# First MLP of a two-layer backbone block: VectorE's modulation steps regrouped in blocks 1 to 4, and one GpSimd sum moved in block 7

### What does this kernel compute?

```python
def modulate(x, g, shift, scale):
    return rms_norm(x, g) * (1.0 + scale) + shift

def squared_relu_mlp(h, w_in, w_out):
    return jnp.square(jax.nn.relu(h @ w_in)) @ w_out

ml = jnp.split((c_act @ w_mod[i] + b_mod[i])[:, None, :], 6, axis=-1)
mc = jnp.split(cc_act @ w_mod[i] + b_mod[i], 6, axis=-1)
...
xl = xl + ml[5] * squared_relu_mlp(modulate(xl, norm_mlp_g[i], ml[3], ml[4]), w_mlp_in[i], w_mlp_out[i])
xc = xc + mc[5] * squared_relu_mlp(modulate(xc, norm_mlp_g[i], mc[3], mc[4]), w_mlp_in[i], w_mlp_out[i])
```

### What was edited?

Three things. In blocks 1 to 4 only two of the eight modulation steps stand ahead of the first `joined` instead of four; steps 2 and 3 stand where 4 and 5 stood, steps 4 and 5 follow the addition of tile 0, and steps 6 and 7 (with the split behind the eighth) that of tile 1, where one step each stood. In blocks 2 to 4 VectorE waits for the low part of the fourth product's weights before its first step. In block 7 GpSimd makes the sum for the fourth product's weights ahead of the low part of the third product's, not behind it.

```diff
+HELD = (1, 2, 3, 4)
...
                     summed(a11, w_sum, a11, ALU.subtract)
                     low(w + 1, 4)
-                    low(w + 2, 4)
+                    if b < 7:
+                        low(w + 2, 4)
                     raw_here(2)
                     pool.wait_ge(w_sums, n + 3)
                     pool.wait_ge(lo_made, w + 2)
                     summed(w_sum, a12, a11, ALU.subtract)
+                    if b == 7:
+                        low(w + 2, 4)
                     for j in range(3, 11 if b < 6 else 7):
                         low(w + j, 4)
...
-                    early = 4 if b < 5 else 6
+                    early = 6 if b > 4 else 2 if b in HELD else 4
+                    if 1 < b and b in HELD:
+                        dve.wait_ge(lo_made, M0 + block_first(b) + 4)
                     steps(c, range(early))
                     joined(1, 3, 0)
                     steps(c, range(early, early + 1))
...
                         for m in range(8):
                             add_tile(b, m)
                             if m < 2:
-                                steps(c, range(6 + m, 7 + m))
+                                steps(c, range(4 + 2 * m, 6 + 2 * m) if b in HELD else range(6 + m, 7 + m))
                             if m == 4:
                                 extract_late(c, 0)
```

### Where does the old version spend its time?

One profiled execution on the slowest core, in us unless ns is written; L12 is line 12 of the kernel. 1 busy time (PEld: TensorE's weight loads), 2 busy tenths in 40 slices (PEclk: granted clock), 3 DMA queues, 4 the chain that ended last, 5 costly groups with the idle time before them and its releaser, 6 DMA issues.

```text
span 1601.4 us, 24062 instructions
## 1 busy us (share of the span) xinstructions
PE 1574.1 (98%) x9272; PEld 1410.1 (88%) x9272; DVE 884.1 (55%) x1360; ACT 607.0 (38%) x1013; POOL 900.5 (56%) x1103
## 2 busy tenths in 40 slices
PE   8999999999999999999999999999999999999998
PEld 5889988988999999999998888878889878888887
DVE  5696357256674555646566746049965753232234
ACT  4422466336343252441542411258853412222222
POOL 2543565335877768767762657344415855555562
PEclk9999999999999999999999999999999999999999
DMA  9473212212042242232352222110003332323221
GB/s 363 184 285 136 93 41 100 81 52 93 16 156 80 79 149 72 96 132 85 134 176 80 93 79 92 66 43 1 2 14 132 130 121 93 105 92 100 83 93 53
DMA packets 50349, 163.15 MB, mean 102 GB/s; under 512 B 6337, under 2 KB 8769, under 8 KB 46657
## 3 DMA queue, kind: packets, MB, share of 16 engines
q1 hardware_dynamic: 50240, 161.68, 29.4%
HBM read 158.78 MB, written 2.10 MB: 100 GB/s over the span
## 4 chain that ended last, share of the span: by engine, by line
PE 83%; DVE 7%; POOL 3%; issue 3%; ACT 2%; DMA 1%; SPq 0%; POOLq 0%; DVEq 0%; ACTq 0%
PE ps L2109 23%; PE ps L2110 23%; PE ps L2111 23%; PE ps L2748 3%; PE ps L2710 2%; PE ps L2737 1%; PE ps L2615 1%; DVE mod_acc L1450 1%; POOL w_lo L745 1%; PE ps L2603 1%; PE ps L2643 1%; POOL raw L771 1%; PE ps L2427 1%; POOL w_sum L771 1%; DMA mod_big<-w_mod_dram 1%
## 5 line engine op out<-in xcount | busy, mean ns | idle before, releaser
L745 POOL TENSOR_TENSOR w_lo<-raw,w_hi 128x256 fp32r<-128x256 f32 x776 | 634.0, 850 | 479.9 <-ACT w_hi L951 350.4
L2109 PE MATMUL ps<-h,w_hi 128*128 128x512 f32 (+2 forms) x1016 | 358.0, 352 | 6.5 <-POOL w_lo L745 2.3
L2110 PE MATMUL ps<-h,w_lo 128*128 128x512 f32 (+2 forms) x1016 | 355.4, 350 | 0.0
L2111 PE MATMUL ps<-h,w_hi 128*128 128x512 f32 (+2 forms) x1016 | 355.4, 350 | 0.0
L2109 PEld LDWEIGHTS ps<-h,w_hi 128*128 128x128 f32 x1016 | 192.5, 189 | 31.5 <-issue 5.8
L2111 PEld LDWEIGHTS ps<-h,w_hi 128*128 128x128 f32 x1016 | 192.2, 189 | 16.9
L2110 PEld LDWEIGHTS ps<-h,w_lo 128*128 128x128 f32 x1016 | 192.5, 189 | 16.4
L1671 DVE SCALAR_TENSOR_TENSOR xl<-ps,mods,xl 128x384 f32<-128x384 f32 (+2 forms) x144 | 73.0, 539 | 209.4 <-PE ps L2111 208.2
L951 ACT ACTIVATE w_hi<-raw 128x1024 fp32r<-128x1024 f32 x120 | 126.5, 1054 | 113.9 <-PE ps L2111 106.9
L2109 PE MATMUL ps<-hidl,w_hi 128*128 128x384 f32 (+2 forms) x448 | 151.5, 338 | 2.0 <-DVE hidl L1712 1.5
L2110 PE MATMUL ps<-hidh,w_lo 128*128 128x384 f32 (+2 forms) x448 | 150.5, 336 | 0.0
(11 more groups left out here) (301 smaller groups left out, 3165.5 us busy)
## 6 DMA issues: line engine op xcount, KB each, us to landing
raw<-units_dram SPq DMA_DIRECT2D x187, 512.0 KB, 3.4
mod_ring<-w_mod_dram SPq DMA_DIRECT2D x96, 256.0 KB, 4.1
mod_big<-w_mod_dram SPq DMA_DIRECT2D x16, 1024.0 KB, 9.9
mod_late<-w_mod_dram SPq DMA_DIRECT2D x8, 1024.0 KB, 7.6
xl<-x_dram SPq DMA_DIRECT2D x2, 2048.0 KB, 8.2
bias<-bias_dram SPq DMA_DIRECT2D x8, 384.0 KB, 3.8
xc<-ctx_dram SPq DMA_DIRECT2D x2, 1024.0 KB, 10.3
out_dram<-out_t SPq DMA_DIRECT2D x16, 128.0 KB, 1.8
```

The lines of the kernel that those rows point to most:

```text
L745: ins = nc.gpsimd.tensor_tensor(w_lo[:, s, sl], src[:, sl], w_hi[:, s, sl].bitcast(F32), op=ALU.subtract)
L2109: mm(out, a[0], b[1], start=start, stop=False, skip_group_check=onto)
L2110: mm(out, a[1], b[0], start=False, stop=False, skip_group_check=onto)
L2111: return mm(out, a[0], b[0], start=False, stop=stop, skip_group_check=onto)
```

### How long did it take before?

| | |
|---|---|
| time, median of 3 runs | 1601.54 us (1600.46 to 1601.66) |
| the profiled execution's own time | 1603.16 us |
| its span | 1601.4 us |
| PE (matmuls) busy | 1574.1 us, 98% |
| DVE busy | 884.1 us, 55% |
| POOL busy | 900.5 us, 56% |
| ACT busy | 607.0 us, 38% |
| mean granted TensorE clock | 0.994 |

### What happened to the run time?

The edit cost 1.0% of the run time.

| | before | changed |
|---|---|---|
| time, median | 1601.52 us (1600.46 to 1601.66) | 1617.2 us (1616.04 to 1618.79) |
| ratio | | 1.0101, 95% interval 1.0089 to 1.0114 |
| span of the profiled execution | 1601.4 us | 1614.2 us |
| its own time | 1603.16 us | 1616.04 us |

The kernel became 1% slower. First the whole list of what TensorE waited for in the first MLP's stretch (400 to 845 us) after the change; columns: us in total, times, longest.

A forecast was written before the change was run, and what follows sets the result against it. TensorE was taken to bound the first MLP, busy 98% of the span. From 1601.5 us, gains of 8.7 and losses of 20 gave about 1613 us, range 1605 to 1620, with 0.91 on slower by over 0.2%.

The forecast's parts named there:

- the hold: Blocks 2 to 4, VectorE's wait for the fourth product's low weights: forecast to remove no wait of TensorE.
- TensorE bounds the stretch: First MLP: TensorE is busy 98% of the span, so every microsecond that it waits is paid in full.
- The slack ahead of tile 4: Tile 4's start behind tile 2's addition: slack about 1.1 us in block 1, 0.4 in block 2, nothing in block 4.
- Stalls: Tile 4, blocks 1 to 4: some 2.5 us in block 1, 3 to 4 us in each other, +13 us.
- The term of block 1: Tile 4 in block 1: with about 1.1 us of slack, two more steps stall it some 2.5 us.
- The clock: Behind the stalls of tile 4 in blocks 1 to 4: four clock losses of about 1.8 us, +7 us.
- The gain in block 1: First joining: a 2.2 us pause, about 1.8 us of half clock and a 0.5 us wait go, -4.7 us.
- The gain in block 7: Fourth product: the earlier sum removes the 2.29 us wait for low weights and a like clock loss, -4 us.
- The way to the other side: Blocks 1 to 4: steps at 1.6 us, stalls about 2 us, full clock; +8 against -8.7, 1600.5 us.

### Why was the prediction right, and where its terms were off?

**Main cause.** The change made the kernel slower, 1617.2 us against 1601.52 us, because in blocks 1 to 4 it puts four modulation steps instead of two between VectorE's additions of tiles 0 and 2. Tile 4 uses the PSUM banks that the addition of tile 2 frees, and TensorE stood before tile 4 for 3.56, 3.58, 3.70 and 4.07 us, 14.9 us in all, where before the change it stood there once, for 0.2 us. With steps 6 and 7 moved behind the addition of tile 2, and all else as changed, the kernel took 1602.0 us. Without VectorE's wait for the fourth product's low weights in blocks 2 to 4 (the hold), and all else as changed, it took 1616.95 us.

**TensorE bounds the stretch, so each wait counts in full.** The prediction built on this, and it held. From the first matmul of block 1's reduction (it stands ahead of tile 5) to that of block 2's the trace has 63.36 us before and 70.00 us after; for the next pairs 63.36 and 68.88, 63.81 and 69.20. That is 6.6, 5.5 and 5.4 us more.

**The slack ahead of tile 4.** The prediction said that TensorE begins tile 4 only a little behind the addition of tile 2, about 0.4 us in block 2, and that two more steps add 3.3 to 4.5 us. The slack was 0.32 us: the addition ended at 541.44 and tile 4 began here in the kernel before, not at 541.9 as the prediction had it:

```profile
541.58 0.33 PE L2111 MATMUL ps<-hidh,w_hi 128*128 128x384 f32 x1
541.76 0.33 PE L2109 MATMUL ps<-hidl,w_hi 128*128 128x384 f32 x1
```

From the addition of tile 0 to the end of that of tile 2 the stretch grew by 3.93 us in block 2 (9.88 to 13.81), within the forecast, but by 4.65 us in block 1 (9.14 to 13.79). (Two steps at 1.6 to 2.4 us each, which the prediction also gives, are 3.2 to 4.8 us, not 3.3 to 4.5.) Stalls were forecast at 2.5 us in block 1 and 3 to 4 us in each of the others, 13 us in all; they were 14.9 us. The term of block 1 was mis-sized by about 1 us: its slack of 1.1 us was right, but it was read where GpSimd stood idle beside the steps (1.45 and 1.41 us), and after the change steps 6 and 7 ran beside GpSimd's sums, at 1.89 and 2.07 us.

**The clock.** Forecast: 1.8 us behind each stall, 7 us. Taken from the matmul spacings (0.32 us at the half clock, 0.173 at the full one) it was 1.45, 2.9, 1.7 and 1.6 us, 7.6 us. In blocks 1, 3 and 4 the half clock lasted 3.0 to 3.4 us of TensorE's work, in block 2 it lasted 6.1 us. Three were a little below the forecast 1.8 us and one well above, so that the sum came out so near is partly luck. So the loss was 22.5 us, where 20 were forecast.

**The gain in block 1.** Forecast at 4.7 us, for a wait of 2.2 us ahead of the sixth product, the half clock behind it and a short wait. They did go; by the matmul spacing before the change they had cost 4.0 us together at the first wait and 0.4 us at the short one (466.8). With the early steps reduced in block 1 alone (the last two behind the addition of tile 2) the kernel took 1599.54 us, 2.5 us less than the 1602.08 us of before, and that includes a new wait of 1.3 us: about 3.8 us. Between the traces of before and after, the stretch from the first tile addition in block 0 to the reduction in block 1 grew by 0.8 us (81.22 to 81.98), although 3.56 and 1.45 us of stall and clock were added: about 4.2 us. The forecast was slightly too high, then, by 0.3 to 0.9 us, and of the right kind.

**The gain in block 7.** Forecast at 4 us; this gain was mis-sized most. With GpSimd's sum in block 7 moved, and nothing else, the kernel took 1599.75 us, 2.3 us less, and the stretch between the reductions on either side of the seven products went from 46.92 to 44.15 us, 2.8 us less. The prediction took off the wait of 2.29 us and 1.8 us of clock, and by the matmul spacing these had indeed cost 4.1 us. But it let nothing come back. In that trace the third product's first matmuls come 0.4 us late, just behind the low part of that product's weights (788.06, then 788.11), which GpSimd now makes behind the sum. And a wait of 0.6 us for VectorE's low part (`h`) stands later in the same block and costs 0.9 us by the spacing. Together that is the 1.3 us that are missing.

**The hold.** VectorE's wait in blocks 2 to 4 was forecast to remove no wait of TensorE, and it does not: 1.0099 of the time before without it, 1.0101 with it, intervals overlapping. It moved step 0 of block 2 from 497.7 to 504.3 us and made it slower, and nothing of that reached TensorE.

**The sum.** -4.2 and -2.7 us of gain and +22.5 us of loss give +15.6 us, by the traces; the medians differ by 15.7 us. The profiled span grew by 12.8 us, since the parts ahead of and behind this stretch, which the change doesn't touch, were 1.5 and 1.2 us shorter in that execution: in each of them the clock fell once in the trace before (behind waits that end at 392.61 and 1285.73) and not in the trace after. The forecast, 1613 us, was too low by 4.2 us: 2.5 us too little loss, and 1.8 us of gain that did not come. Both misses went the same way, so the forecast did not come near by errors that cancelled.

**The way to the other side.** The prediction named one: the added steps run unhindered at 1.6 us each, the stalls shrink to about 2 us, and the clock stays full, which gives 1600.5 us (by its own terms 1600.8). The first held for two of the four steps alone (1.40 and 1.42 us in block 2, without the 0.21 us between them; the other two, beside GpSimd, took 1.91 and 2.07 us). The other two did not hold: every stall was over 3.5 us, and every one went with a fall of the clock.

**An expectation that failed.** I had thought that moving steps 6 and 7 behind the addition of tile 2 would leave up to 2 us of waits and give 1596 us. It left 5.3 us, 1.1 to 1.4 us in each of the four blocks ahead of the reduction in front of tile 5, and gave 1602.0 us, which can't be told from the kernel before. By the matmul spacing these waits cost 6.3 us, and there most of the gain of blocks 1 and 7 (about 7 us) is spent again: the steps moved off one deadline stand in front of the next one.

### What carries over to other kernels?

Work taken off one deadline of an in-order engine lands in front of the next: before moving side work, list for each place the time from the instruction's input to the moment when the bounding engine needs the output. An engine that is 55% busy over the span can have 0.3 us of room in the very stretch that counts. A pause of the bounding engine is to be priced with the clock behind it, here half as much again.

### What did the runs show of the hardware?

The granted clock's answer to a pause does not follow from the pause's length. With steps 6 and 7 behind the addition of tile 2, waits of 1.1 to 1.4 us ahead of tile 5 cost no clock: behind the one of 1.44 us the matmul spacing went back to 0.17 us. In the first MLP's stretch of all traces every wait of 2.2 us and above went with a fall to 0.50, the lower of TensorE's two levels, but the price behind 3.6 us was 1.45 us in one block and 2.9 us in the next. The fall is not tied to the restart either: in blocks 1, 2 and 4 of the changed kernel it came 0.2 to 0.7 us before TensorE resumed, in block 3 only five matmuls after it. And the same wait can cost clock in one execution and none in another. These lines show the first matmul behind one wait of 2.16 us in the second half of the program, before and after the change:

```profile
1285.73 0.79 PE L2109 MATMUL ps<-hid_lo,w_hi 128*128 128x512 f32 x1 [2.16 <-DVE hid_lo L1685]
...
1299.88 0.50 PE L2115 MATMUL ps<-hid_lo,w_hi 128*128 128x512 f32 x1 [2.16 <-DVE hid_lo L1689]
```

In the 4 us from 1286 the granted clock was 0.67 before; in the 4 us from 1300 it was 1.00 after. A wait of 1.5 us just ahead of block 0's tiles did the same: half clock behind it in two traces (the kernel before, and the changed kernel with steps 6 and 7 behind tile 2), full clock in two others (the changed kernel without VectorE's wait in blocks 2 to 4, and the kernel before with only block 7's sum moved). What decides it these runs don't show. So a price of the clock read from one pause can be off by a microsecond for the next, or the next can cost none. The Trainium skill, "TensorE: Matmul & The Clock Gate", Part 1, gives the gate two states, 1.2 and 2.4 GHz, and for one busy core no third; the trace agrees, with 0.50 and 1.00 in all windows that lie wholly within one state.

A modulation step on VectorE (two instructions of 128x512) took 1.42 us while GpSimd stood idle (at 533.63 in block 2 of the changed kernel) and 2.07 us while it worked (538.57). GpSimd had stood for 3.74 us before the first of these lines:

```profile
535.23 3.72 POOL L772 TENSOR_TENSOR w_sum<-raw 128x256 f32<-128x256 f32 x4 [3.74 <-issue]
539.09 4.95 POOL L772 TENSOR_TENSOR raw<-raw 128x256 f32<-128x256 f32 x4
```

The Trainium skill, "GPSIMD Engine Reference", Specifications, says that GpSimd shares its SBUF interfaces with VectorE and that VectorE instructions with two SBUF inputs contend with it. These instructions have two such inputs, and the 0.65 us agree with that. Step 0, whose instructions read one tensor beside a scalar, was slowed as well: in block 2 it took 0.87 us where GpSimd stood idle and 1.82 us where VectorE's wait had moved it beside GpSimd's work. In these traces the price of a step depends on the place that it is moved to: beside GpSimd's work it costs up to half as much again as where it was read, and step 0 twice as much.
